# Modulation by blocks of weights, and a regrouping of 64-row score products

### What does this kernel compute?

```python
def adaln(cond, w_ada, b_ada):
    m = jax.nn.silu(cond) @ w_ada + b_ada
    return jnp.split(m, 3, axis=-1)

def hybrid_layer(...):
    shift, scale, gate = adaln(c, w_ada, b_ada)
    shift_c, scale_c, gate_c = adaln(c_ctx, w_ada, b_ada)
    h = rmsnorm(x, norm_g) * (1 + scale[:, None]) + shift[:, None]
    hc = rmsnorm(ctx, norm_g) * (1 + scale_c) + shift_c
    q, k, v, za, u, bg, cg, zc = jnp.split(h @ w_in, SPLIT_POINTS, axis=-1)
    ...

def _hybrid_mixer(...):
    ...
        s1 = jnp.einsum('bhqd,bhkd->bhqk', sl(qa1), ka1) * scale + rel
        s2 = jnp.einsum('bhqd,bhkd->bhqk', sl(qa2), ka2) * scale + rel
        a1, a2 = softmax(s1), softmax(s2)
        sb = (jnp.einsum('bhqd,bhkd->bhqk', sl(qb), kb) * scale
              + (c_q[..., None] - cum[:, :, None, :]))
    ...
```

### What was edited?

The modulation is done for each of the four blocks of `w_ada`, two slices at a time. The loads of the first two weight tiles move ahead of the loads of blocks 1 and 2. The unread products ahead of the first sum go from 4 to 19, those behind block 0 from 3 to 2, and the 3 behind block 1 go. The products of the second tile are taken up earlier among those of the first. ScalarE copies blocks 1, 2 and 3 ahead of slices 2, 4 and 6. The waits on the count of modulation steps are for 20 where they were for 10, since each block now counts five. In the scores the four products of 128 rows stand together, and the four of 64 rows behind them.

```diff
-        def turned_rows(i):
-            return bank(4, 8 * i, 8 * i + 8)
+        def turned_rows(n, m=0, count=1):
+            return bank(4, 32 * n + 8 * m, 32 * n + 8 * (m + count))
...
             ada_load(0)
+            tile_load(0)
             ada_load(1)
-            tile_load(0)
+            tile_load(1)
             ada_load(2)
-            tile_load(1)
             ada_load(3)
...
             norm_rms("x0")
             ada_row(0)
-            ada_row(1)
             act.wait_ge(S["cond_out"], 16)
...
-            norm_hi("x0", {3: [lambda: ada_row(2)],
-                           4: [lambda: ada_row(3),
-                               lambda: ctx_square(0), lambda: ctx_square(1), ctx_rms]})
+            norm_hi("x0", {2: [lambda: ada_row(1)],
+                           4: [lambda: ada_row(2)],
+                           6: [lambda: ada_row(3), lambda: ctx_square(0), lambda: ctx_square(1), ctx_rms]})
...
-            def modulation(h):
-                k = slice(4 * h, 4 * h + 4)
+            def modulation(n):
+                k = slice(2 * n, 2 * n + 2)
...
-                dve.wait_ge(S["ada_turned"], 2 * h + 2)
+                dve.wait_ge(S["ada_turned"], n + 1)
...
             norm_rstd("x0")
-            modulation(0)
             dve.wait_ge(S["rstd_spread"], 1)
             for k in range(0, KT, 2):
-                if k == 4:
-                    modulation(1)
+                modulation(k // 2)
                 x_scaled(k)
                 x_scaled(k + 1)
+                if k == 6:
+                    norm_rstd("ctx")
                 x_low(k)
                 x_low(k + 1)
-                if k == 4:
-                    norm_rstd("ctx")
...
-            clock_kept(4)
+            clock_kept(19)
             sum_squares("x0")
             spread("x0")
             ada_columns(0)
             turn_rows(0)
-            clock_kept(3)
+            clock_kept(2)
             ada_columns(1)
-            turn_rows(1)
-            clock_kept(3)
...
-            first_rows(0, [0, 1])
+            first_rows(0, [0])
+            turn_rows(1)
+            first_rows(0, [1])
+            tile_ready(T_ATT + 1)
+            first_rows(1, [0, 1])
             ada_columns(2)
             first_rows(0, [2])
             turn_rows(2)
-            tile_ready(T_ATT + 1)
-            first_rows(1, [0])
-            ada_columns(3)
-            first_rows(1, [1])
-            turn_rows(3)
             first_rows(1, [2])
             first_rows(0, [3])
+            ada_columns(3)
             first_rows(1, [3])
-            first_rows(0, [4, 5])
-            pe.wait_ge(S["ada_step"], 10)
+            turn_rows(3)
+            first_rows(0, [4])
+            first_rows(1, [4])
+            first_rows(0, [5])
+            first_rows(1, [5])
+            pe.wait_ge(S["ada_step"], 20)
             spread("ctx")
-            first_rows(1, [4])
             first_rows(0, range(6, KT)).then_inc(S["tile_done"], 1)
-            first_rows(1, range(5, KT)).then_inc(S["half_done"], 2)
+            first_rows(1, range(6, KT)).then_inc(S["half_done"], 2)
...
                 for c in range(2):
+                    for m in range(2):
+                        nc.tensor.matmul(bank(2 + 2 * m + c), q_high[m][:, j % 4, :],
+                                         keys_sb[m][:, c * BANK:(c + 1) * BANK], start=True, stop=False)
+                for c in range(2):
                     x = slice(c * BANK, (c + 1) * BANK)
-                    for m in range(2):
-                        nc.tensor.matmul(bank(2 + 2 * m + c), q_high[m][:, j % 4, :], keys_sb[m][:, x], start=True,
-                                         stop=False)
                     for m, here in enumerate(HALVES):
                         last = nc.tensor.matmul(bank(2 + 2 * m + c), q_low[here, j % 4, :], keys_sb[m][here, x],
                                                 start=False, stop=True)
```

More of the change, by code:

```diff
@@ L843, in mix_pair @@
                         m = GATE_LOADS[u]
-                        act.wait_ge(S["ada_step"], 10 + m - 1)
+                        act.wait_ge(S["ada_step"], 20 + m - 1)
                         act.dma_start(GATE_W[m], w_gate[m]).then_inc(S[gate_in(m)], 16)
@@ L1427, in _ @@
                                   ).then_inc(S["cond_turned"], 1)
-            def modulation(h):
-                k = slice(4 * h, 4 * h + 4)
+            def modulation(n):
+                k = slice(2 * n, 2 * n + 2)
                 both = mod[:, 0:16, :].rearrange("p (a k) c -> p a k c", a=2)[:, :, k, :]
-                rows = bank(4, 0, 64).rearrange("p (a k j c) -> p a k j c", a=2, k=4, c=2)
+                rows = turned_rows(n, 0, 4).rearrange("p (a k j c) -> p a k j c", a=2, k=2, c=2)
                 bias = (vec[:, V_BADA:V_BADA + 16].rearrange("p (a k o) -> p a k o", a=2, o=1)[:, :, k, :]
-                        .to_broadcast([P, 2, 4, 2]))
-                dve.wait_ge(S["ada_turned"], 2 * h + 2)
+                        .to_broadcast([P, 2, 2, 2]))
+                dve.wait_ge(S["ada_turned"], n + 1)
                 nc.vector.tensor_tensor(both, rows[:, :, :, 0, :], bias, ALU.add).then_inc(S["ada_step"], 1)
                 for j in range(1, 4):
-                    dve.wait_ge(S["ada_step"], 5 * h + j)
+                    dve.wait_ge(S["ada_step"], 5 * n + j)
                     nc.vector.tensor_tensor(both, rows[:, :, :, j, :], both, ALU.add).then_inc(S["ada_step"], 1)
-                dve.wait_ge(S["ada_step"], 5 * h + 4)
-                nc.vector.scalar_tensor_tensor(out=gs[:, k, :], in0=mod[:, 8 + 4 * h:12 + 4 * h, :], scalar=1.0,
+                dve.wait_ge(S["ada_step"], 5 * n + 4)
+                nc.vector.scalar_tensor_tensor(out=gs[:, k, :], in0=mod[:, 8 + 2 * n:10 + 2 * n, :], scalar=1.0,
                                                in1=vec[:, V_NORM:V_NORM + 8].rearrange("p (m o) -> p m o", o=1)[:, k, :]
-                                               .to_broadcast([P, 4, 2]), op0=ALU.add, op1=ALU.mult
+                                               .to_broadcast([P, 2, 2]), op0=ALU.add, op1=ALU.mult
                                                ).then_inc(S["ada_step"], 1)
-                dve.wait_ge(S["ada_step"], 5 * h + 5)
+                dve.wait_ge(S["ada_step"], 5 * n + 5)
             def x_scaled(k):
@@ L1734, in _ @@
             dve.drain()
-            dve.wait_ge(S["ada_step"], 18)
+            dve.wait_ge(S["ada_step"], 28)
             def add_square(name, norm, s, i):
@@ L2288, in turn_rows @@
                 for m in range(4):
-                    last = nc.tensor.matmul(turned_rows(4 * (m // 2) + 2 * (n % 2) + m % 2),
+                    last = nc.tensor.matmul(turned_rows(n, m),
                                             mrow[:, n % 2, m * P:(m + 1) * P],
```

### What does the profiler show before the change?

How to read it: one execution, slowest core, us unless ns; L and a number is a source line. 1 busy time by engine, 2 the same in 40 slices (tenths; PEclk the granted TensorE clock), 3 DMA queues, 4 the chain that set the end, 5 groups by cost and what they waited for, 6 DMA issues and landing times.

```text
span 1159.6 us, 14438 instructions; the slowest of 8 cores (1155.3 to 1159.6 us)
## 1 busy us (share of the span) xinstructions
PE 1113.7 (96%) x5857; PEld 913.2 (79%) x5857; DVE 676.7 (58%) x929; ACT 533.2 (46%) x748; POOL 182.4 (16%) x103
## 2 busy tenths in 40 slices
PE   3899999999999999999999999999999999989997
PEld 2578888888888888788778897887778787767886
DVE  3358675566428563476673666545432335787977
ACT  3263443344334443344621256254434435878764
POOL 0214121431224121521223100000010120000000
PEclk7899999999999999999999999999999999999999
DMA  9926224240143113330243344503130327996994
GB/s 286 322 85 172 76 91 145 77 123 25 52 149 98 34 37 110 110 94 19 91 132 107 106 141 161 201 1 127 37 109 1 109 73 255 352 333 228 333 342 151
DMA packets 30465, 159.32 MB, mean 137 GB/s; under 512 B 4016, under 2 KB 4280, under 8 KB 18240
## 3 DMA queue, kind: packets, MB, share of 16 engines
q1 hardware_dynamic: 23328, 127.21, 33.4%
q10 hardware_dynamic: 7072, 31.20, 8.7%
HBM read 148.92 MB, written 4.23 MB: 132 GB/s over the span
## 4 chain that ended last, share of the span: by engine, by line
PE 81%; DVE 11%; DMA 3%; ACT 3%; issue 1%; POOL 0%; ACTq 0%; SPq 0%; DVEq 0%
PE ps L2210 11%; PE ps L2212 11%; PE ps L2211 11%; PE ps L2863 4%; PE ps L2868 4%; PE ps L2225 4%; PE ps L2858 4%; PE ps L2227 3%; PE ps L2229 3%; PE ps L2490 3%; PE ps L2467 3%; PE ps L2648 2%; PE ps L2650 2%; PE ps L2649 2%; PE ps L2776 2%; PE ps L2720 2%
## 5 line engine op out<-in xcount | busy, mean ns | idle before, releaser
L2210 PE MATMUL ps<-act_hi,w_hi 128*128 128x512 f32 x480 | 190.9, 398 | 0.7 <-DVE rope_sb L1637 0.5
L2212 PE MATMUL ps<-act_hi,w_lo 128*128 128x512 f32 x480 | 187.8, 391 | 0.0
L2211 PE MATMUL ps<-act_lo,w_hi 128*128 128x512 f32 x480 | 186.9, 389 | 0.0
L575 POOL CAST w_hi<-raw 128x1024 fp32r<-128x1024 f32 x39 | 41.4, 1060 | 422.0 <-PE ps L2212 160.4
L2212 PEld LDWEIGHTS ps<-act_hi,w_lo 128*128 128x128 f32 x480 | 90.1, 188 | 20.4
L2210 PEld LDWEIGHTS ps<-act_hi,w_hi 128*128 128x128 f32 x480 | 90.1, 188 | 20.0 <-issue 2.5
L2211 PEld LDWEIGHTS ps<-act_lo,w_hi 128*128 128x128 f32 x480 | 90.2, 188 | 16.1
L830 ACT ACTIVATE pt_hi<-ps 128x640 fp32r<-128x640 f32 (+1 forms) x64 | 43.5, 680 | 124.3 <-PE ps L2467 124.3
L577 POOL TENSOR_TENSOR w_lo<-raw,w_hi 128x1024 fp32r<-128x1024 f32 x39 | 99.9, 2562 | 3.1
L1677 DVE TENSOR_TENSOR pt_lo<-ps,pt_hi 128x640 fp32r<-128x640 f32 (+1 forms) x64 | 50.5, 789 | 76.9 <-ACT pt_hi L830 76.8
L619 POOL TENSOR_TENSOR bias<-bias,mask 128x1024 f32<-128x1024 f32 x8 | 18.9, 2383 | 293.5 <-DMA mask<-in_mask_t_dram 216.7
(11 more groups left out here) (463 smaller groups left out, 2601.2 us busy)
## 6 DMA issues: line engine op xcount, KB each, us to landing
act<-in_own_halves_dram SPq DMA_DIRECT2D x54, 1024.0 KB, 11.4
raw<-in_w_stream_dram SPq DMA_DIRECT2D x56, 512.0 KB, 3.7
ada<-in_w_ada_dram SPq DMA_DIRECT2D x8, 1024.0 KB, 27.8
rope_sb<-in_rope_dram ACTq DMA_DIRECT2D x4, 1024.0 KB, 6.0
stage<-in_x_t_dram ACTq DMA_DIRECT2D x8, 512.0 KB, 4.1
wa<-in_kv_halves_dram SPq DMA_DIRECT2D x4, 1024.0 KB, 9.8
qw<-in_q_halves_dram SPq DMA_DIRECT2D x4, 1024.0 KB, 8.4
wb<-in_kv_halves_dram SPq DMA_DIRECT2D x4, 1024.0 KB, 7.7
```

What stands on the lines that cost most here:

```text
L2210: nc.tensor.matmul(out, wh, xh, start=start, stop=False, skip_group_check=onto)
L2211: nc.tensor.matmul(out, wh, xl, start=False, stop=False, skip_group_check=onto)
L2212: return nc.tensor.matmul(out, wl, xh, start=False, stop=stop, skip_group_check=onto)
```

### How long did it take before?

| | before |
|---|---|
| median of 2 runs | 1215.72 us (1165.61 to 1265.82) |
| the profiled execution | 1162.05 us, span of its slowest core 1159.6 us |
| spans of the 8 cores | 1155.3 to 1159.6 us |
| busy, slowest core | PE 1113.7 us (96%), VectorE 676.7 (58%), ScalarE 533.2 (46%), GpSimd 182.4 (16%) |
| the chain that ended last | PE 81%, VectorE 11%, transfers 3%, ScalarE 3%, issue 1% |

### What was expected?

It took TensorE's wait for a chain to bound the first 80 us and TensorE itself the scores; 11 to 12 us from the start and 2 us from the scores, counted from 1165.61, gave 1151 us, range 1142 to 1162.

### Faster or slower?

The edit saved 0.85% of the run time.

| | before | after |
|---|---|---|
| median | 1163.29 us (8 runs) | 1153.88 us (9 runs) |
| the profiled execution | 1162.05 us, span 1159.6 us | 1152.84 us, span 1151.0 us |
| spans of the 8 cores | 1155.3 to 1159.6 us | 1143.7 to 1151.0 us |

The ratio is 0.9915, with a 95% interval of [0.9904, 0.9926]: about 10 us less, and within 2%. In some executions of every kernel, one of the first two of before among them, some cores had a lower granted clock and the time was 1% or more longer.

The account below looks back on a forecast made before the run.

Parts of the forecast that it names:

- the start: First 80 us: a shorter chain ahead of the weight products lets two weight tiles end near 68 us; net 11 to 12 us.
- the scores: Own scores, near 800 to 970 us: halving changes between product shapes saves perhaps 0.2 us in each of eight rounds, 2 us.
- the long warm-up: Ahead of the square sums: nineteen warm-up products close TensorE's idle gap, so sums, spreading and block 0 run faster; net 3.5 us.
- The first weight products start at the fast rate: Beginning of the first weight products: they run at the fast rate from their start, which saves another 2 us.
- The first weight products move to 39 us: Start of the weight products on TensorE: from 48.85 us to about 39.
- After that VectorE sets the pace: During the first two weight tiles: VectorE waits some 2 us at each of blocks 1 to 3, about even with before.
- the split of the third tile: Ahead of the third weight tile: its split, covered by fewer products, returns about 1 us of the gain.
- What follows shifts whole: Everything behind the first two weight tiles depends on their results, not absolute time, so it shifts by the whole gain.

Follow-up runs that it names:

- The start of the change alone: The changed kernel with the score products back in the order of before; lowest group 1156.33 to 1158.14 us, ratio to before 0.993.

### Why the prediction held in its range and was wrong in several steps

It forecast 1151 us, between 1142 and 1162, and no change beyond 2%. The kernel took 1153.88 us for 1163.29: 9.4 us less. Forecast were 11 to 12 us from the start and 2 us from the scores; the runs of each part alone gave 5.7 and 2.6 us. That the forecast still lies only 2.9 us below the result is in part luck: it counted from 1165.61 us, 2.3 us above the median of the kernel before, which hid part of the overrated gain, and the scores gave more than forecast. Its terms make 1151.6 to 1152.6 us, so the 1151 is also a little below its own sum.

**What caused the gain.** It is the sum of two causes, each run alone. The start of the change alone took 1156.3 to 1158.1 us where the kernel before took 1162.4 to 1164.3: in the changed kernel TensorE begins its weight products 7.8 us earlier on the mean of the cores, since the first modulation no longer waits for the second block of modulation weights, and 5.3 us of it are left at the third weight tile (its first product marks the end of the first two tiles). The scores' new order alone took 1161.1 to 1161.3 us where the kernel before took 1162.8 to 1165.4, and gained 2.9 to 3.2 us across its eight rounds on every core. Within the start, the modulation by blocks, with the order of loads and products that belongs to it, is the cause and not the long warm-up: with 4 unread products in place of 19 the lead at the third tile was still 5.0 us. The order of the loads was not tried by itself; in both traces the first weight product waits on all eight cores for VectorE's low part and not for a load.

**The long warm-up (19 unread products ahead of the square sums in place of 4), forecast at 3.5 us: the step that failed first.** The reasoning was that with it the square sums, their spreading and block 0, all between 25 and 34 us, would run in 0.62 of their time. The square sums did so (1.94 us for 3.57 on the slowest cores), but the spreading took 3.07 us for 3.78 and block 0 2.51 for 3.08. In this stretch, from 25 to 31 us, the granted clock was 0.58 to 0.80 on the eight cores of the change, and 0.50 with the short warm-up. Where it was 1.00, on two cores of the changed kernel with its idle gap filled, the spreading took 2.05 us and block 0 1.92: the step had the cost of a low clock about right and was wrong in that the long warm-up would leave a full one. On the mean of the cores the long warm-up was worth 1.7 us at the first weight product, and most of it was then given back.

**"The first weight products start at the fast rate", forecast at 2 us: the step that cost most.** They started earlier, but behind a gap, and the change had itself taken out three unread products behind block 1. Between block 1 (ended at 38.7 us) and the first scaled slice (41.5 us, both on the slowest core) TensorE idled 2.2 to 3.6 us on six cores, and on these the granted clock was down for part or all of the next 6 us, at 0.5 on the slowest ones. The two cores that idled 1.4 and 1.6 us kept 1.00. The forecast 2 us came from the slowest core of the kernel before, core 4, whose products began at a low clock; five of its eight cores, core 0 among them, ran theirs at 1.00 and had nothing to gain there (stretch, length and busy time of PE, granted clock, transfers' share, GB/s; core 4, then core 0, of before):

```profile
48.00:52.00 4.00, 3.15 (x8) 0.58 1.02 341
```

```profile
48.00:52.00 4.00, 3.29 (x16) 1.00 0.99 343
```

So the stretch from the first weight product to the third tile grew, from 30.4 to 32.9 us on the mean of the cores, where the forecast had it shrink. Three unread products put back into that gap held the clock at 1.00 on every core, made the stretch 30.7 us and brought the third tile from 74.1 to 71.1 us, with the time at 1150.7 to 1153.1 us. With the gap filled the long warm-up is worth 2.6 us at the third tile; with the gap open it was worth 0.25 us there, less than two executions of the same start differ (0.85 us), and 1.3 us between the median times. So the warm-up brought TensorE to the gap earlier and the gap took most of it back.

**"The first weight products move to 39 us": 41.2 us on the mean.** The larger part is the warm-up's shortfall: the turning of block 0 began 1.8 us earlier on the mean (34.0 us for 35.8), not 3.5. Besides, GpSimd's split of the second tile came forward by 5.5 us on the mean where VectorE's first low part came forward by 8.4, and now falls on the low parts on four cores. Core 2 and then core 3 (timelines near 38 us, GpSimd's subtraction and VectorE's low part):

```profile
37.89 2.36 POOL L577 TENSOR_TENSOR w_lo<-raw,w_hi 128x1024 fp32r<-128x1024 f32 x1
38.70 2.64 DVE L1458 SCALAR_TENSOR_TENSOR act_lo<-stage,mod,act_hi 128x1024 fp32r<-128x1024 f32 x1
```

```profile
37.37 2.40 POOL L577 TENSOR_TENSOR w_lo<-raw,w_hi 128x1024 fp32r<-128x1024 f32 x1
39.91 1.28 DVE L1458 SCALAR_TENSOR_TENSOR act_lo<-stage,mod,act_hi 128x1024 fp32r<-128x1024 f32 x1
```

Where the two overlap, the operation takes 2.64 us instead of 1.28 and ends 1.1 us behind GpSimd's; the first low part of cores 0 and 7 took 2.04 and 3.41 us in the same way, and the second of core 5 3.40. An estimate from these rows is 0.5 us at the first weight product on the mean of the eight cores. The Trainium skill, "SBUF — State Buffer", section "Summary: rules for kernel authors", has it that with two SBUF inputs on VectorE while GpSimd reads SBUF "the second one to issue fully blocks until the first finishes"; the 1.1 us, near the 1.28 us that the operation takes alone, agree with that. A kernel with the split moved away was not run, so this cause is read from the rows and not shown by a change.

**"After that VectorE sets the pace": wrong, at little cost.** VectorE did wait longer than forecast for blocks 1 to 3, 8.2 us in sum. But on the slowest core TensorE had no idle row between 41.5 us and the wait for the third tile, so its own work and its clock set the end of the two tiles; with the gap filled and the clock at 1.00 there was none either, but for 0.56 us on one core. The forecast 1 us for the split of the third tile was there, with 0.98 us.

**"What follows shifts whole": held.** The mean lead of 5.3 us at the third tile was 5.2 us at 570 us.

**The scores, forecast at 0.2 us a round: mechanism right, forecast half of the size.** A round of eight products took 2.07 us with two changes to the 64-row form and 1.67 us with one, 0.40 us less, eight times. TensorE is the limit there, so it reached the end: the mean lead over before grew from 5.9 us ahead of the rounds to 8.9 behind them and was 9.0 at the last products.

### What carries over to other kernels?

When a chain is shortened ahead of dense products, look at what TensorE does right before them: filling an idle stretch of 2 to 3 us was worth 3.0 us at the next mark, more than the long warm-up 15 us earlier was worth by itself. The two belong together: without the filling the long warm-up brought 0.25 us, without the long warm-up the filling brought 0.6, neither clear of the 0.85 us by which two executions differ, and both brought 3.2 (the third tile at 71.1 us for 74.3), so neither should be judged by a run without the other. A product row that is "busy" isn't proof of full clock, so read the granted clock of each stretch and on all cores before a product's duration is carried from one place to another. Where products of two heights alternate, grouping them by height costs no arithmetic and gained 0.4 us here for each pair of changes, there and back, that fell away.

### What did the runs show of the hardware?

Cores with nearly the same program and times differ by whether the clock fell: an idle time of 2.26 us ahead of the first weight product left one core of the run with the short warm-up at 1.00, and one of 2.18 us let another, in the changed kernel, fall to 0.5. In the kernel before, five cores idled 2.6 to 3.3 us there and kept 1.00, while one that idled 2.39 us had 0.58 behind it. The length of the idle time alone therefore doesn't tell whether the clock falls. So a single execution's mean over the cores moved by 0.85 us between two kernels with the same start (74.1 and 73.2 us at the third tile).

Two 64-row products more cost 0.24 us (four in 0.66 us for two in 0.42), about the 0.23 us of one product of 128 rows, as if two of them ran at a time. The Trainium skill, "TensorE: Matmul & The Clock Gate", section "Part 3: Packing small matmuls — row/col tiling", tells of products on parts of the array that run at once, and the rows agree.
